# A score product over 64 rows instead of 128, and K's low part kept in one copy

### What is the reference?

```python
qkv = (x @ w_qkv).reshape(bsz, rows, GRID_W, 3, NA_HEADS, HEAD_DIM)
q = qkv[:, :, :, 0] * HEAD_DIM ** -0.5
k = qkv[:, :, :, 1]
...
    s = jnp.einsum('bqhd,bakhd->bhqak', q_r, k_b, preferred_element_type=jnp.float32)
    ...
    s = jnp.where(col_in[:, None, :], s + bias, -jnp.inf)
    pr = jax.nn.softmax(s, axis=(-2, -1))
    return jnp.einsum('bhqak,bakhd->bqhd', pr.astype(v.dtype), v_b)
```

### What does the change do?

The first score product (Q's high and low rows against K's high part, over 128 rows) stays. The second (against K's low part) takes the 64 rows on which Q's high part lies, and no longer adds Q's low part times K's low part. The copies of K's low part to the other 64 partitions (two of four DMAs for each pair from the second on) are left out, and the count that TensorE waits for goes down with them. The loads of the first pair stay as they were.

```diff
                 for h in range(2):
                     own, other = slice(HEAD * h, HEAD * (h + 1)), slice(HEAD * (1 - h), HEAD * (2 - h))
-                    for part in range(2):
-                        if h == 0 and part == 0:
-                            sp.wait_ge(proj_free, 2 * PAIR_GROUPS * jn + (4 + 4))
-                        sp.dma_start(k_st[part][other, par, h, :].bitcast(F32),
-                                     k_st[part][own, par, h, :].bitcast(F32)).then_inc(k_doubled, 16)
+                    if h == 0:
+                        sp.wait_ge(proj_free, 2 * PAIR_GROUPS * jn + (4 + 4))
+                    sp.dma_start(k_st[0][other, par, h, :].bitcast(F32),
+                                 k_st[0][own, par, h, :].bitcast(F32)).then_inc(k_doubled, 16)
...
                 if u == 0:
-                    pe.wait_ge(k_doubled, 64 * j + 128)
+                    pe.wait_ge(k_doubled, 32 * j + 128)
...
                 pe.wait_ge(score_done, UNITS * j + (u + 1))
-                for part in range(2):
-                    mm = nc.tensor.matmul(score_ps[u % 2][:, 0:P * len(keys)], q_st[:, par, h, g * P:(g + 1) * P],
-                                          k_st[part][:, par, h, cols], start=(part == 0), stop=(part == 1))
-                mm.then_inc(score_full, 1)
+                nc.tensor.matmul(score_ps[u % 2][:, 0:P * len(keys)], q_st[:, par, h, g * P:(g + 1) * P],
+                                 k_st[0][:, par, h, cols], start=True, stop=False)
+                own = slice(HEAD * h, HEAD * (h + 1))
+                nc.tensor.matmul(score_ps[u % 2][:, 0:P * len(keys)], q_st[own, par, h, g * P:(g + 1) * P],
+                                 k_st[1][own, par, h, cols], start=False, stop=True).then_inc(score_full, 1)
```

### Where does the old version spend its time?

The page is one execution under the profiler, slowest core; times in us unless marked ns, Lnnn a source line. Parts: engine busy times, 40 slices in busy tenths (PEclk is TensorE's granted clock), DMA queues, the critical chain, the costliest instruction groups (busy, mean ns, idle before and its releaser), DMA issues.

```text
span 1210.4 us, 17064 instructions
## 1 busy us (share of the span) xinstructions
PE 1198.8 (99%) x5708; PEld 1004.1 (83%) x5708; DVE 860.4 (71%) x1659; ACT 614.6 (51%) x1194; POOL 214.4 (18%) x262
## 2 busy tenths in 40 slices
PE   9999999999999999999999999999999999999997
PEld 7888888888887888888888888888888888888886
DVE  5785666666667668679677777677764565688786
ACT  5654676767767614244444444444454433333571
POOL 1312555555554424100000000000000000000000
PEclk9999999999999999999999999999999999999999
DMA  9669543344444977593555647566579785778533
GB/s 283 179 191 296 141 111 92 77 126 112 110 128 122 293 207 203 179 330 99 201 202 203 228 173 243 184 216 218 181 273 362 278 292 195 278 241 307 182 105 105
DMA packets 172134, 240.46 MB, mean 199 GB/s; under 512 B 12048, under 2 KB 93072, under 8 KB 171664
## 3 DMA queue, kind: packets, MB, share of 16 engines
q1 hardware_dynamic: 170848, 237.14, 59.9%
q0 software_dynamic: 1056, 2.10, 1.0%
q10 hardware_dynamic: 144, 0.13, 0.0%
HBM read 163.17 MB, written 68.87 MB: 192 GB/s over the span
## 4 chain that ended last, share of the span: by engine, by line
PE 94%; DMA 2%; DVE 2%; issue 1%; ACT 1%; SPq 0%; DVEq 0%; ACTq 0%
PE bank L3304 25%; PE bank L3272 25%; PE bank L1719 12%; PE bank L1902 7%; PE bank L3228 6%; PE bank L1753 5%; PE bank L1858 3%; PE bank L1835 3%; PE bank L1819 3%; PE bank L1783 1%; PE bank L1895 1%; DMA ple_embedding<-embedding_place 1%; DMA v_parts<-v_tile_parts 1%; PE bank L331 1%; DMA k_lo_twice<-k_lo_twice 0%
## 5 line engine op out<-in xcount | busy, mean ns | idle before, releaser
L1054 POOL TENSOR_TENSOR probabilities<-probabilities,total_reciprocal 128x384 f32<-128x384 f32 (+1 forms) x128 | 99.0, 774 | 156.6 <-DVE total_reciprocal L1549 156.5
L3272 PE MATMUL bank<-x_combination,weight_parts 128*128 128x512 f32 x504 | 118.5, 389 | 0.0
L1252 ACT ACTIVATE probabilities<-negated_scores,negated_max 128x384 f32<-128x384 f32 (+1 forms) x128 | 75.5, 590 | 82.3 <-DVE negated_max L1543 82.2
L3272 PEld LDWEIGHTS bank<-x_combination,weight_parts 128*128 128x128 f32 x504 | 94.6, 188 | 19.6
L1719 PE MATMUL bank<-act_T_hi,w_qkv_hi 128*128 128x512 f32 x232 | 93.3, 402 | 0.0
L1719 PE MATMUL bank<-act_T_lo,w_qkv_hi 128*128 128x512 f32 x232 | 91.1, 393 | 0.0
L1719 PE MATMUL bank<-act_T_hi,w_qkv_lo 128*128 128x512 f32 x232 | 91.1, 393 | 0.0
L1543 DVE CUSTOM_DVE_ANT_0 negated_scores<-bank,bias_inner 128x384 f32<-128x384 f32 x96 | 53.2, 554 | 47.8 <-issue 47.3
L2630 ACT ACTIVATE hidden_staging<-hidden_staging 128x512 f32<-128x512 f32 x48 | 30.4, 632 | 95.0 <-DVE hidden_staging L2970 95.0
L3272 PE MATMUL bank<-act_T_hi,weight_parts 128*128 128x512 f32 x240 | 77.3, 389 | 0.0
L3304 PE MATMUL bank<-x_combination,hidden_parts_odd 128*128 128x512 f32 (+1 forms) x324 | 73.1, 381 | 0.0
(11 more groups left out here) (296 smaller groups left out, 2985.1 us busy)
## 6 DMA issues: line engine op xcount, KB each, us to landing
hidden_combinations<-hidden_staging SPq DMA_DIRECT2D x112, 256.0 KB, 2.3
w_ff_in<-in_w_ff SPq DMA_DIRECT2D x27, 1024.0 KB, 8.2
weight_raw<-in_w_ff SPq DMA_DIRECT2D x25, 1024.0 KB, 5.4
weight_raw<-hidden_combinations SPq DMA_DIRECT2D x14, 1024.0 KB, 5.5
hidden_in<-hidden_combinations SPq DMA_DIRECT2D x14, 1024.0 KB, 5.9
v_parts<-v_tile_parts SPq DMA_DIRECT2D x16, 512.0 KB, 7.9
v_hi_lo<-v_parts SPq DMA_DIRECT2D x8, 1024.0 KB, 6.7
weight_raw<-in_na_w_qkv SPq DMA_DIRECT2D x14, 512.0 KB, 3.9
```

The source lines that it names most:

```text
L1054: nc.gpsimd.tensor_tensor(prob[:, u % 4, 0:n], prob[:, u % 4, 0:n], recip[:, u % 4:u % 4 + 1].to_broadcast([P, n]), ALU.mult).then_inc(pro ...
L1252: nc.scalar.activation(prob[:, u % 4, 0:n], score[:, u % 2, 0:n], ACT.Exp, scale=-1.0, bias=nmax[:, u % 4:u % 4 + 1], accum_out=total[:, u ...
L3272: mm = nc.tensor.matmul(bank, w1_part(wp, u, p)[:, k, :], x_part(ap, p, k), start=(k == 0 and n == 0 and p in (1, 5, 6)), stop=(k == KH4 - ...
```

### How fast was the old version?

| | |
|---|---|
| median of the kernel before | 1212.11 us (1211.63 to 1212.59, 2 runs) |
| the profiled execution, its own time | 1212.18 us |
| the profiled execution, its span | 1210.4 us |
| granted TensorE clock, mean | 0.999 |
| busy: TensorE products / weight loads | 1198.8 / 1004.1 us |
| busy: VectorE / ScalarE / GpSimd | 860.4 / 614.6 / 214.4 us |
| DMA moved over the span | 240.46 MB |

### What did the forecast say?

The prediction took TensorE, busy 99% of the span, to bound the kernel. From 1212.1 us it took 2 us of wait, giving 1210, and added 0.5 for small losses: 1210.5 us, range 1207 to 1230 us.

### Did it help?

Slower: a run takes 3.2% more time than it did.

The changed kernel takes 1251.66 us (1251.43 to 1251.90, 2 runs) against 1212.11 us before: ratio 1.0323, 95% interval 1.0305 to 1.0341, so 39.6 us slower. The profiled execution took 1251.90 us with a span of 1250.1 us. The granted clock is 0.999 in both, the 2.4 GHz level.

A forecast was written before the change was run, and what follows sets the result against it.

The forecast's parts named there:

- TensorE bounds the kernel: Where the change acts: TensorE busy 99% of the span, carrying 94% of the chain that ended last.
- The other engines: VectorE, ScalarE and GpSimd: forecast to have the same work as before.
- a product's own time goes with its columns: TensorE's score products: distances of 0.17 and 0.18 us said to go with the 384 columns streamed.
- the 128 products at the same distances: TensorE's stream: rows halved, columns left, so the same distances and nothing gained.
- 0.5 us in its sum: TensorE's stream: 0.5 us added for small losses where a 64-row product stands between 128-row ones.
- The strongest case against it: TensorE's weight loads: row changes break overlap, 128 units pay 2 x 188 ns, 48 us, about 1258 us; slower-by-over-2% chance 0.18.
- The chance of 0.18: Whole kernel: the chance given to a time slower by over 2%.
- The upper end of the range, 1230 us: TensorE's stream: about 70 ns lost at each of 256 changes of rows, 18 us.
- The gain of 2 us: TensorE's wait for K's low copy: 2.5 us idle in 8 places, most of it, about 2 us, to go.

### Why was the prediction wrong?

**The main cause.** TensorE, busy 99% of the span, pays for going from 128-row products to a 64-row product and back. The change put 128 products of 64 rows among full ones, so it made 256 changes, and the stretch from the first to the last score product grew from 310.3 to 350.0 us, 39.7 / 128 = 0.31 us for each short product or 0.155 us for each change on average. With the 64-row products alone and all copies kept the kernel took 1251.15 us, against 1251.66 us for the change. With the short form for one head of two it took 1233.00 us, half of the loss (the kernel before took 1213.16 us beside these). With the short product done twice in a row it grew from 1251.66 by another 20.8 us, about what the columns of the second one take (20.2 us by the distances), so it is the change and not the short product that costs.

**What held.** TensorE bounds the kernel: the loss in its stream came out whole at the end. The other engines did the same work in the same time. And a product's own time goes with its columns, not with its rows: a short product behind a short one added 0.17 us for 384 columns, as a full one does.

**The step that failed.** The prediction said that halving the rows and keeping the columns would leave the 128 products at the same distances, and put 0.5 us in its sum for all losses beside the short products. In place of that 0.5 us the stretch grew by 39.7 us. The prediction treated the distance as a property of the product, where it is one of the product and what stands ahead of it. In the kernel before, each load runs under the product before it. After the change the load of a short product begins 0.26 us after the start of the full one ahead, though that one's columns take 0.17 us, and it is recorded together with its own product. The first score product is followed 0.09 us later than before, the second 0.19 us later, and the turns of the probabilities behind them, whose first load has lost its lead as well, add 0.06 us.

**The strongest case against it** was that the change of rows breaks the overlap of a weight load with the product ahead, and it is what happened. It was priced at 2 x 188 ns for each short product, 48 us, and 1258 us. The mechanism was right and its size somewhat too high: a short product pays 0.31 us (39.7 / 128), not 0.376. A weight load's 188 ns in the profile is its whole duration; loads in a row start 0.11 us apart. The distances allow an estimate of how the price divides. On the way in, 0.09 us pass between the end of the full product's columns and the short load, and then 0.11 us of load that nothing covers, together 0.20 us. With two short products in a row that 0.11 us stands alone: the second starts 0.28 us after the first, though its columns add 0.17. On the way out it is 0.09 and 0.06 us, together 0.15 us. The sum, 0.35 us, is a little above the 0.31 us, probably as short waits are covered. What the 0.09 us consist of is not shown. The chance of 0.18 was too low for this case: nothing in the profile of before held a single product of other than 128 rows, so it could not speak for the forecast that the overlap would survive either. The upper end of the range, 1230 us, took 70 ns for each change, a figure with no row behind it, where 155 ns was measured on average.

**The gain of 2 us**, forecast because TensorE would no longer wait for the copy of K's low part, was mis-sized too. With the low copies left out from the third pair on and both products at 128 rows the kernel took 1213.02 us against 1213.16, ratio 0.9998 (0.9989 to 1.0007). The wait fell from 2.5 to 0.3 us in the trace, and the time did not follow by an amount that can be seen. In the changed kernel the wait would have been gone anyway: with 64-row products and all copies kept, the trace has none of it.

**Rows, columns and the overlap of loads.** A weight load took 183 ns for 64 rows and 188 ns for 128. The Trainium skill, in "TensorE: Matmul & The Clock Gate", section "LDWEIGHTS (loading the stationary operand)", says that a load's time goes with its columns and not with the rows of the contraction; the trace agrees. In the kernel before, full loads ran under full products: the load of the second score product began at 227.12 us, its product at 227.29. And with two short products in a row the second load began 0.18 us ahead of its product, on the same rows as the product before it. The same page of the Trainium skill, in "The mechanism" under "Packing small matmuls", lets a weight load be pulled ahead of running products where its row group doesn't conflict or where it goes to the background weight buffer, but then says that loads overlap running products only where the row group differs. Against that last rule these measurements decide. What lost the overlap was the step from one height to the other.

**What stays open.** Whether the step needs another number of rows, or whether going from partitions 0 to 63 to partitions 64 to 127 at the same height costs as well: no kernel had two such products side by side. The division of the price between the way in and the way out is an estimate from distances; no kernel had the one without the other.

### What carries over to other kernels?

Where TensorE is the bound, fewer rows in a product save nothing in its stream, and a lone product of half the height cost about 0.31 us here, going in and coming out together. Keep one height through a stream, or gather the short products so that several share one pair of changes: with two in a row, of the same weights, the second cost its columns alone. The copies that a half-height operand makes needless were worth nothing that can be measured here: leaving most of them out gave a ratio of 0.9998, with an interval of about 0.1% to either side.

### What did the runs show of the hardware?

- A 64-row product right behind a full one, and a full one right behind it, each lose the overlap of their weight load, at about 0.31 us for the two changes together (39.7 us for 128 short products), at a granted clock of 0.999 (2.4 GHz).
- The idle time that this makes is told in the profile as "issue" on the load path (35.6 us in 126 places) and as no idle time on the product side, as the short product's record then begins with its load: the short products have a median of 437 ns where the full ones had 334.
- With two 64-row products in a row, on the same rows and with the same weights, the second load begins 0.18 us ahead of its product, and the second product adds 0.17 us for 384 columns, like a full one.
- It makes no difference for the sum on which half of the partitions the short product lies: with those of partitions 0 to 63 alone the loss was 19.8 of 39.7 us.
